# The next pair's key projection in 24 pieces inside the inverse levels of an RWKV-7 mixer

## Chip, cores and metric
One core of one Trainium2 chip runs the whole program. The metric is the device time of one launch in microseconds. The kernel before was timed in three runs; one more execution was taken with the hardware profiler.

## What is computed
Two layers of a diffusion trunk over 512 sample tokens and 128 prompt tokens, width 1024, all in float32. The change lies in the even layer's RWKV-7 mixer, which has 12 heads of 64 in six head pairs. Cut to what matters:

```python
proj = h @ P['ev_w_in'][j]
r, k, v, u = jnp.split(proj, [D_A, 2 * D_A, 3 * D_A], axis=-1)
# for each of two directions, over the tokens:
s_kk = jnp.einsum('zbhvk,zbhk->zbhv', S, kk_t)
S = (S * w_t[..., None, :] - s_kk[..., None] * (kk_t * a_t)[..., None, :]
     + v_t[..., :, None] * k_t[..., None, :])
y = jnp.einsum('zbhvk,zbhk->zbhv', S, r_t)
```

The kernel does the scan in blocks of 128 tokens. In a block the recursion is a triangular system, and the inverse of its matrix is built by doubling: levels of block size 1, 2, 4, 8, 16 and 32 inside 64x64 blocks, and a last step for the 64x64 corners.

## The kernel before
`even_heads()` runs six head pairs. Each engine has one instruction stream, written out by hand; semaphores order them. The first five pairs are one loop body, `heads(True)`, run five times (`pe.Fori(0, HP - 1)`); the sixth is `heads(False)`, a second copy of the code. In `heads(True)` the features of the next pair are made between the steps of the present one; in `heads(False)` there is no next pair.

**Tiles.** T = 640 tokens are NT = 5 blocks `g`. `h` (128 x 8 x 640) is the normed input, `win` the weights of a pair (8 chunks of 128 rows, for query, key and value). A projection is a sum over the KC = 8 chunks into `pair(q)`, two banks of PSUM: a bank holds 512 float32 columns, so the columns are split as 512 and 128.

**Inverse levels.** They are NZ = 30 rounds `q`, five blocks by six levels, and two more in which the pipeline drains. In round `q` TensorE does `correct(q)` (L851 to L867: 16 matmuls of 64x64 with 64 columns, into two banks chosen by `zbank(q)`), then `middle(q - 2)` (L869 to L880: 8 such matmuls; from block number 25 on `corner_middle`, 4 matmuls). `correct(q)` waits for the copies of rounds up to q - 2 (`upto("x_new", q - 1)`) and, from the second level on, for ScalarE's copy of the product `middle(q - 5)`. The five first rounds of a pair use a matmul with the identity (`tables`) in place of that product. VectorE takes round `q` with one predicated copy out of PSUM (L1358). ScalarE copies the middle products to SBUF (L1086).

**What rides along.** In every third round, q = 2, 5 to 23, TensorE does one whole chunk of the next pair's key projection (L914, L915, with the matmuls in L735), and VectorE does one step of the last pair's tail after its copy (L1363, L1364): four quarters of a reciprocal, a scaling, a shift, a gating and a bonus. Ahead of the first chunk TensorE takes the new weights (`take_weights`, round 2). The last matmul of the last chunk signals `e_ready`; ScalarE waits for that and for `tail_done` behind its copy u = 24, then copies the key projection to `raw` (L1005). GpSimd then forms the sum of neighbours (L1171), and VectorE the shift (L1221). Both ScalarE's later copies and TensorE's `slot_read()` after the loop stand behind it in their own streams.

**After the levels.** VectorE copies the diagonal blocks, TensorE and ScalarE make the corners, and four steps `j` over the state follow, with the rest of the next pair's projections (`FILL`) between them.

Of the kernel before, what the change touches and what calls it, by code (L numbers as in the profile page):

```python
# [27 lines left out]
KC = D // P  # L28
NS, NP = 512, 128
T = NS + NP  # L30
# [39 lines left out]
def build(nc, t):  # L70
    ctx = ExitStack()
    with ctx:
        def sb(name, shape, dt=F32):
            return ctx.enter_context(nc.sbuf_tensor(name, shape, dt))
# [6 lines left out]
        def sem(name):  # L81
            if name.startswith(("slab", "act_done", "dve_done", "pool_done", "sp_done", "pe_done", "swdma")):
                if name not in lasting:
                    lasting[name] = ctx.enter_context(nc.semaphore(name))
                return lasting[name]
            if name not in passing:
                passing[name] = scope[-1].enter_context(nc.semaphore(name))
            return passing[name]
# [11 lines left out]
        h = sb("h", [P, KC, T])  # L100
# [13 lines left out]
        def pair(q):  # L114
            return psf[:, q * 1024:q * 1024 + T]
# [500 lines left out]
        def even_heads():  # L616
# [6 lines left out]
            win = ca(KC, 3, P)  # L623
# [41 lines left out]
            Q, K, VV = 0, 1, 2  # L665
# [7 lines left out]
            with stage() as block:  # L673
# [48 lines left out]
                def _(pe):  # L722
                    HALF = ((0, HD), (HD, P))

                    def slot_read():

                        pe.wait_ge(sem("e_read"), 1).then_inc(sem("e_read"), -1)

                    def project(s, q, chunks):

                        if chunks[0] == 0 and s != K:
                            slot_read()
                        for c in chunks:
                            for a, b in halves:
                                last = pe.matmul(pair(q)[:, a:b], win[:, c, s], h[:, c, a:b], start=c == 0, stop=c == KC - 1)  # L735
                        if chunks[-1] == KC - 1:
                            last.then_inc(sem("e_ready"), 1)

                    def low_rank(s, z, q):

                        if s:
                            slot_read()
                        for a, b in halves:
                            last = pe.matmul(pair(q)[:, a:b], w2[z * HD:z * HD + HD, s], lora[z * HD:z * HD + HD, s, a:b], start=True, stop=True)
                        last.then_inc(sem("e_ready"), 1)
# [17 lines left out]
                    def take_weights():  # L763

                        pe.wait_ge(sem("win_in"), 64).then_inc(sem("win_in"), -64)  # L765
# [41 lines left out]
                    def heads(following):  # L807
# [3 lines left out]
                        n = 0  # L811
                        for tt in range(NT):
                            for z in range(2):
                                if n >= 4:
                                    pe.wait_ge(sem("mat_read"), 2).then_inc(sem("mat_read"), -2)
                                for k, src in enumerate((nb, kp)):
                                    for hh in range(2):
                                        lo, hi = hh * HD, hh * HD + HD
                                        last = pe.matmul(ps[:, 4 + (n + hh) % 4, k * 256:(k + 1) * 256], src[lo:hi, z, tt], ar[lo:hi, z, tt], start=True, stop=True)  # L819
# [6 lines left out]
                            for z in range(2):  # L826
                                pe.transpose(ps[:, tt % 2, z * P:(z + 1) * P], nb[:, z, tt], ident)
                                last = pe.transpose(ps[:, tt % 2, (2 + z) * P:(3 + z) * P], kp[:, z, tt], ident)
# [4 lines left out]
                            if tt == 1:  # L833
                                pe.wait_ge(sem("yvar_read"), 1).then_inc(sem("yvar_read"), -1)
                                for k in range(NT):
                                    last = pe.transpose(pair(1)[:, k * P:(k + 1) * P], rkv[:, VV, k * P:(k + 1) * P], ident)
# [14 lines left out]
                        def correct(q):  # L851

                            g, zb = q % NT, zbank(q)
                            upto("x_new", q - 1)
                            if q >= NT:
                                upto("yw_copied", q - NT + 1)
                            for z in range(2):
                                for hh in range(2):
                                    for k, (lo, hi) in enumerate(HALF):
                                        to, te = (lo, hi) if q >= NT else HALF[1 - k]  # L860
                                        lhs, rhs = (yw[lo:hi, g, z, hh], invT(g, z, hh, lo, hi)) if q >= NT else (eye64[lo:hi], mat[lo:hi, g, z, hh, 0, lo:hi])
                                        pe.matmul(ps[to:te, zb, slotT(z, hh):slotT(z, hh) + HD], lhs, rhs, start=True, stop=True)  # L862
                                    for k, (lo, hi) in enumerate(HALF):
                                        to, te = HALF[1 - k] if q >= NT else (lo, hi)
                                        lhs, rhs = (invT(g, z, hh, lo, hi), yw[lo:hi, g, z, hh]) if q >= NT else (mat[lo:hi, g, z, hh, 0, lo:hi], eye64[lo:hi])
                                        last = pe.matmul(ps[to:te, zb + 1, slotN(z, hh):slotN(z, hh) + HD], lhs, rhs, start=True, stop=True)  # L866
                            last.then_inc(sem("z_ready"), 1)  # L867

                        def middle(u):  # L869

                            g = u % NT
                            upto("x_new", u + 1)
                            upto("yw_copied", u - 1)
                            for z in range(2):
                                for hh in range(2):
                                    for k, (lo, hi) in enumerate(HALF):
                                        to, te = HALF[1 - k]
                                        at = (z * 2 + hh) * HD
                                        last = pe.matmul(ps[to:te, 2 + u % 2, at:at + HD], mat[lo:hi, g, z, hh, 0, lo:hi], inv(g, z, hh, lo, hi), start=True, stop=True)  # L879
                            last.then_inc(sem("yw_ready"), 1)  # L880

                        def corner_middle(u):

                            g = u % NT
                            upto("x_new", u + 1)
                            upto("yw_copied", u - 1)
                            for hh in range(2):
                                for z, (lo, hi) in enumerate(HALF):
                                    to, te = HALF[1 - z]
                                    last = pe.matmul(ps[lo:hi, 2 + u % 2, hh * HD:(hh + 1) * HD], mat[lo:hi, g, z, hh, 0, to:te], inv(g, z, hh, lo, hi), start=True, stop=True)  # L890
                            last.then_inc(sem("yw_ready"), 1)
# [11 lines left out]
                        for q in range(NZ + 2):  # L903
                            if q < NZ:
                                correct(q)
                            if 0 <= q - 2 < NZ - NT:
                                middle(q - 2)
                            elif q >= 2:
                                corner_middle(q - 2)
                            if q == 2:  # L910
                                pe.wait_ge(sem("r_copied"), 1).then_inc(sem("r_copied"), -1)
                            if following and q == 2:
                                take_weights()
                            if following and q % 3 == 2 and q < 3 * KC:  # L914
                                project(K, 0, (q // 3,))  # L915
                        if following:
                            slot_read()
                        for g in range(NT):
# [6 lines left out]
                        for j, cells in enumerate(steps):  # L925
# [5 lines left out]
                            for q, (z, tt) in enumerate(cells):  # L931
                                for hh in range(2):
                                    lo, hi = hh * HD, hh * HD + HD
                                    last = pe.matmul(ps[:, 7, q * P + lo:q * P + hi], mat[:, tt, z, hh, 0], rs[:, q, lo:hi], start=True, stop=True)
# [8 lines left out]
                            for q, (z, tt) in enumerate(cells):  # L943
                                pe.matmul(ps[:, 4, q * P:(q + 1) * P], tokm[:, tt, 2 + z], vtok[:, tt], start=True, stop=False)
                                last = pe.matmul(ps[:, 4, q * P:(q + 1) * P], tokm[:, tt, z], us[:, z, tt], start=False, stop=True)
# [4 lines left out]
                        for tt in range(NT):  # L950
                            for z in range(2):
                                pe.matmul(pair(3)[:, tt * P:(tt + 1) * P], s0[:, z, tt], ar[:, z, tt, 1], start=z == 0, stop=False)
                            for z in range(2):
# [3 lines left out]
                                for hh in range(2):  # L957
                                    lo, hi = hh * HD, hh * HD + HD
                                    last = pe.matmul(pair(3)[lo:hi, tt * P:(tt + 1) * P], vtok[:, tt, lo:hi], mat[:, tt, z, hh, 3], start=False, stop=z == 1)
# [4 lines left out]
                        for a, b in halves:  # L964
                            last = pe.matmul(pair(0)[:, a:b], wg, lora[:, 2, a:b], start=True, stop=True)
                        last.then_inc(sem("gate_ready"), 1)
                        pe.wait_ge(sem("y_sbuf"), 1).then_inc(sem("y_sbuf"), -1)
                        for a, b in halves:
                            last = pe.matmul(pair(2)[:, a:b], headones, ysb[:, a:b], start=True, stop=True)
# [20 lines left out]
                    with pe.Fori(0, HP - 1) as i:  # L990
                        heads(True)
                    heads(False)

                @block.scalar
                def _(act):
# [73 lines left out]
                    def heads(following):  # L1069
# [13 lines left out]
                        for u in range(NZ):  # L1083
                            g, w = u % NT, 4 * HD if u < NZ - NT else 2 * HD
                            act.wait_ge(sem("yw_ready"), 1).then_inc(sem("yw_ready"), -1)  # L1085
                            act.activation(yw[:, g].rearrange("p z h n -> p (z h n)")[:, 0:w], ps[:, 2 + u % 2, 0:w], ACT.Copy).then_inc(sem("yw_copied"), 1)  # L1086
                            if u == 3 * KC:
                                act.wait_ge(sem("tail_done"), 1).then_inc(sem("tail_done"), -1)
                                if following:
                                    copy_raw(K)  # L1090
# [1286 lines left out]
```

## Time and profile before

| | us |
|---|---|
| median of three runs | 2788.39 |
| lowest, highest | 2772.75, 2791.35 |
| profiled execution, its own time | 2781.73 |
| its span, first to last instruction | 2779.9 |
| TensorE matmul busy, share of the span | 2430.9, 87% |
| VectorE busy, share | 1804.9, 65% |
| ScalarE busy, share | 1262.2, 45% |
| mean granted TensorE clock | 0.909 |

The median stands for the runs; every duration below comes from the one profiled execution, which is 6.7 us shorter. In the profile PE is the matmul part of TensorE and PEld its weight loads, DVE is VectorE, ACT ScalarE, POOL GpSimd. One float32 matmul of the program appears as two weight loads and two matmul records. Ends of matmuls are modelled, so their starts are the safer reading. The granted clock is in parts of 2.4 GHz. A wait on "issue" is one for which the profile shows no semaphore.

### The profile page before, as it was taken

What the parts mean: (1) busy time and instruction counts of PE and PEld (TensorE: products, weight loads), DVE (VectorE), ACT (ScalarE), POOL (GpSimd) and SP (SyncE); (2) the same over time, 40 slices, a digit from 0 to 9 for tenths busy, and PEclk for the clock granted to TensorE, in tenths of its full rate; (3) what the DMA queues carried; (4) which work ended last, traced back from release to release, by engine and by line L of the source; (5) the groups of instructions that cost most, each with busy time, mean ns of one, the idle gap of its engine ahead of it and who ended that gap; (6) DMA issues with size and microseconds to landing.
All of it is one profiled execution on the core that took longest, in us unless ns stands there. A gap on an engine that the chain in (4) does not pass through costs nothing. (4 is left out here: it accounts for less than half of the span.)

```text
span 2779.9 us, 51370 instructions
## 1 busy us (share of the span) xinstructions
PE 2430.9 (87%) x19272; PEld 1637.1 (59%) x19272; DVE 1804.9 (65%) x2298; ACT 1262.2 (45%) x1550; POOL 157.5 (6%) x161
## 2 busy tenths in 40 slices
PE   6986988888888876949999999789986799999995
PEld 3443767676767664636666666555554566666664
DVE  1234656565555641169999999649624799999992
ACT  2111322222322220048788778520312788888881
POOL 1001000000000000000000000000000000000000
PEclk8987999899889986969999999879997899999995
DMA  8861010101010002069999999630104899999992
GB/s 314 336 249 52 4 29 3 28 3 28 3 29 3 3 4 99 2 254 370 386 387 385 386 387 386 231 125 1 61 1 167 313 378 385 387 386 386 385 338 85
DMA packets 172549, 539.30 MB, mean 194 GB/s; under 512 B 12449, under 2 KB 43809, under 8 KB 172258
## 3 DMA queue, kind: packets, MB, share of 16 engines
q1 hardware_dynamic: 165858, 514.62, 48.8%
q0 software_dynamic: 6528, 22.29, 3.4%
q8 instruction: 128, 2.10, 0.3%
q14 instruction: 35, 0.29, 0.0%
HBM read 510.28 MB, written 26.61 MB: 193 GB/s over the span
## 5 line engine op out<-in xcount | busy, mean ns | idle before, releaser
L1845 DVE TENSOR_TENSOR wl<-raw,wh 128x1024 fp32r<-128x1024 f32 x768 | 896.4, 1221 | 69.4 <-DVEq L1844 60.7
L1791 ACT ACTIVATE wh<-raw 128x1024 fp32r<-128x1024 f32 x768 | 796.6, 1058 | 199.4 <-ACTq L1790 191.9
L1728 PE MATMUL ps<-wh,xs 128*80 128x512 f32 x3072 | 846.9, 394 | 6.7 <-PEq L1723 6.7
L1728 PEld LDWEIGHTS ps<-wh,xs 128*80 128x80 f32 x3072 | 450.7, 148 | 246.6 <-issue 9.1
L1728 PE MATMUL ps<-wl,xs 128*80 128x512 f32 x1536 | 477.8, 392 | 0.0
L1728 PEld LDWEIGHTS ps<-wl,xs 128*80 128x80 f32 x1536 | 228.0, 148 | 127.8 <-issue 1.4
L1358 DVE COPY_PREDICATED wk<-m,ps 128x512 f32<-128x512 uint8 x180 | 130.9, 732 | 111.8 <-DVEq L1357 111.4
L735 PE MATMUL ps<-h,wk 128*128 128x512 f32 (+1 forms) x576 | 188.5, 471 | 11.2 <-PEq L765 11.2
L1086 ACT ACTIVATE wk<-ps 128x256 f32<-128x256 f32 (+1 forms) x180 | 65.3, 365 | 204.5 <-ACTq L1085 204.5
L735 PEld LDWEIGHTS ps<-h,wk 128*128 128x128 f32 x576 | 99.6, 204 | 91.7 <-issue 88.9
L1953 PE MATMUL ps<-h,wk 128*128 128x128 f32 (+1 forms) x512 | 141.4, 438 | 10.6 <-PEq L1983 9.4
L1953 PEld LDWEIGHTS ps<-h,wk 128*128 128x128 f32 x512 | 78.3, 192 | 73.8 <-issue 73.8
L862 PE MATMUL ps<-wk 64*64 64x64 f32 x2400 | 108.7, 226 | 5.8 <-PEq L848 3.6
L879 PE MATMUL ps<-wk 64*64 64x64 f32 x2400 | 100.7, 219 | 14.2 <-issue 14.0
L866 PE MATMUL ps<-wk 64*64 64x64 f32 x2400 | 103.3, 222 | 6.5 <-issue 6.3
L2187 DVE SCALAR_TENSOR_TENSOR wk<-wk 128x670 f32<-128x670 f32 x116 | 96.4, 915 | 0.4 <-DVEq L2181 0.4
L1352 DVE TENSOR_TENSOR wk<-ps,tables 128x512 f32<-128x512 f32 x120 | 74.9, 684 | 32.1 <-DVEq L1351 32.1
L879 PEld LDWEIGHTS ps<-wk 64*64 64x64 f32 x2400 | 86.1, 135 | 16.1 <-issue 16.1
L1705 POOL DMA_INDIRECT ysum<-rows,idx x32 | 50.8, 1586 | 786.7 <-POOLq L1703 786.7
L862 PEld LDWEIGHTS ps<-wk 64*64 64x64 f32 x2400 | 86.5, 134 | 12.7 <-issue 7.7
L819 PE MATMUL ps<-wk 64*128 64x256 f32 x480 | 71.5, 433 | 24.4 <-PEq L810 22.9
L866 PEld LDWEIGHTS ps<-wk 64*64 64x64 f32 x2400 | 86.2, 136 | 7.7 <-issue 7.5
(280 smaller groups left out, 2807.9 us busy)
## 6 DMA issues: line engine op xcount, KB each, us to landing
raw<-in_moe_w_gate SPq DMA_DIRECT2D x64, 2048.0 KB, 10.2
raw<-in_moe_w_up SPq DMA_DIRECT2D x64, 2048.0 KB
raw<-in_moe_w_down SPq DMA_DIRECT2D x64, 2048.0 KB, 12.7
wk<-in_mod_w SPq DMA_DIRECT2D x24, 2048.0 KB, 10.2
wk<-in_ev_w_in SPq DMA_DIRECT2D x18, 512.0 KB, 5.5
wk<-in_od_w_in SPq DMA_DIRECT2D x4, 2048.0 KB, 16.2
ysum<-raw SPq DMA_DIRECT2D x10, 512.0 KB, 16.8
hrow<-rows SPq DMA_DIRECT2D x10, 512.0 KB, 4.7
```

What stands on the lines that cost most here:

```text
L735: last = pe.matmul(pair(q)[:, a:b], win[:, c, s], h[:, c, a:b], start=c == 0, stop=c == KC - 1)
L819: last = pe.matmul(ps[:, 4 + (n + hh) % 4, k * 256:(k + 1) * 256], src[lo:hi, z, tt], ar[lo:hi, z, tt], start=True, stop=True)
L862: pe.matmul(ps[to:te, zb, slotT(z, hh):slotT(z, hh) + HD], lhs, rhs, start=True, stop=True)
L866: last = pe.matmul(ps[to:te, zb + 1, slotN(z, hh):slotN(z, hh) + HD], lhs, rhs, start=True, stop=True)
L879: last = pe.matmul(ps[to:te, 2 + u % 2, at:at + HD], mat[lo:hi, g, z, hh, 0, lo:hi], inv(g, z, hh, lo, hi), start=True, stop=True)
L1352: dve.tensor_tensor(mat[:, tt, z, hh].rearrange("p k n -> p (k n)"), ps[:, 4 + n % 4], tri[:, z], ALU.mult).then_inc(sem("mat_read"), 1)
L1358: dve.copy_predicated(xx[:, g].rearrange("p z k h n -> p z k (h n)"), bcast(lv[:, q // NT], 2, 2), ps[:, zbank(q):zbank(q) + 2, 0:4 * HD]. ...
L1728: last = pe.matmul(ps[0:CAP, b0 + k], lhs[:, xk, c, :], w[:, s, a:b], start=c == 0 and xk == 0 and w is wh, stop=c == KC - 1 and xk == 1)
L1791: act.activation(wh[:, n % SPLIT], raw[:, n // 4 % RAW, n % 4], ACT.Copy).then_inc(sem("high_ready"), 1)
L1845: dve.tensor_tensor(wl[:, n % SPLIT], raw[:, n // 4 % RAW, n % 4], wh[:, n % SPLIT].bitcast(F32), ALU.subtract).then_inc(sem("low_ready"), 1)
L1953: last = pe.matmul(pair(q)[:, a:b], win[:, m // 4, c, m % 4 * P:(m % 4 + 1) * P], h[:, c, a:b], start=c == 0, stop=c == KC - 1)
L2187: dve.scalar_tensor_tensor(to, src, cw[:, c, k:k + 1], to, ALU.mult, ALU.add).then_inc(sem("tap"), 1)
```

## The change
The key projection inside the levels is cut into 24 pieces, three a chunk: columns 0 to 256, 256 to 512 and 512 to 640. One piece is done in each round from q = 2 to q = 25, at the place where a whole chunk stood in every third round. The first two pieces share a bank, so only the first opens the sum there. ScalarE's wait and copy of the key projection move from behind its copy u = 24 to behind u = 25. Nothing else is changed: VectorE's tail steps stay in every third round, and the first pair's projection ahead of the loop stays whole.

```diff
+                    def key_part(n):
+
+                        c, (a, b) = n // 3, ((0, 256), (256, NS), (NS, T))[n % 3]
+                        last = pe.matmul(pair(0)[:, a:b], win[:, c, K], h[:, c, a:b], start=c == 0 and a in (0, NS), stop=c == KC - 1 and b in (NS, T))
+                        if n == 3 * KC - 1:
+                            last.then_inc(sem("e_ready"), 1)
...
                             if following and q == 2:
                                 take_weights()
-                            if following and q % 3 == 2 and q < 3 * KC:
-                                project(K, 0, (q // 3,))
+                            if following and 2 <= q < 3 * KC + 2:
+                                key_part(q - 2)
...
-                            if u == 3 * KC:
+                            if u == 3 * KC + 1:
                                 act.wait_ge(sem("tail_done"), 1).then_inc(sem("tail_done"), -1)
                                 if following:
                                     copy_raw(K)
```

## Rows read from the trace of the kernel before

**Rows 1.** The page, costliest groups: line, operation, count | busy us, mean ns | idle.
```profile
L735 PE MATMUL ps<-h,wk 128*128 128x512 f32 (+1 forms) x576 | 188.5, 471 | 11.2 <-PEq L765 11.2
L862 PE MATMUL ps<-wk 64*64 64x64 f32 x2400 | 108.7, 226 | 5.8 <-PEq L848 3.6
```

**Rows 2.** Windows: levels of pair three, stage behind it, the same of pair four.
```profile
core 0: us, PE busy (x) PEld busy (x) DVE busy (x) ACT busy (x) POOL busy (x), PEclk, DMA share, GB/s
567.63:612.40 44.77, 39.73 (x1378) 33.12 (x1370) 29.64 (x41) 10.68 (x29) 1.56 (x3) 1.00 0.02 4
...
612.40:703.05 90.65, 78.73 (x550) 56.30 (x548) 50.95 (x99) 28.32 (x49) 5.44 (x7) 0.89 0.09 22
746.50:843.62 97.12, 84.73 (x550) 59.88 (x548) 50.95 (x99) 28.39 (x49) 5.44 (x7) 0.82 0.08 21
```

**Rows 3.** Line L1358, rounds 2 to 26 of pairs one to six.
```profile
L1358 DVE COPY_PREDICATED wk<-m,ps x25: 725/733/747, 299.1 to 335.0; 128x512 f32<-128x512 uint8 x25
...
L1358 DVE COPY_PREDICATED wk<-m,ps x25: 723/734/742, 432.7 to 470.2; 128x512 f32<-128x512 uint8 x25
...
L1358 DVE COPY_PREDICATED wk<-m,ps x25: 723/733/740, 569.4 to 606.7; 128x512 f32<-128x512 uint8 x25
...
L1358 DVE COPY_PREDICATED wk<-m,ps x25: 723/734/745, 704.8 to 741.4; 128x512 f32<-128x512 uint8 x25
...
L1358 DVE COPY_PREDICATED wk<-m,ps x25: 724/733/744, 845.4 to 882.7; 128x512 f32<-128x512 uint8 x25
...
L1358 DVE COPY_PREDICATED wk<-m,ps x25: 709/734/743, 980.5 to 1017.2; 128x512 f32<-128x512 uint8 x25
```

**Rows 4.** TensorE's waits, levels of pair three, then of pair six.
```profile
PE ps L879 <- issue: 2.8, 3, 1.5
...
PE ps L866 <- issue: 6.1, 4, 1.9
PE ps L879 <- issue: 2.8, 2, 1.7
```

**Rows 5.** DMA queues in the levels of pair three.
```profile
q8 instruction: 11, 0.18, 1.7%
```

**Rows 6.** Timeline of VectorE: rounds of pair three, then of pair six.
```profile
577.47 0.74 DVE L1358 COPY_PREDICATED wk<-m,ps 128x512 f32<-128x512 uint8 x1 [0.18 <-DVEq L1357]
578.41 0.72 DVE L1358 COPY_PREDICATED wk<-m,ps 128x512 f32<-128x512 uint8 x1 [0.20 <-DVEq L1357]
...
584.04 0.73 DVE L1358 COPY_PREDICATED wk<-m,ps 128x512 f32<-128x512 uint8 x1 [0.40 <-DVEq L1357]
...
586.42 0.73 DVE L1358 COPY_PREDICATED wk<-m,ps 128x512 f32<-128x512 uint8 x1 [0.62 <-DVEq L1357]
587.33 0.73 DVE L1358 COPY_PREDICATED wk<-m,ps 128x512 f32<-128x512 uint8 x1 [0.18 <-DVEq L1357]
...
980.46 0.74 DVE L1358 COPY_PREDICATED wk<-m,ps 128x512 f32<-128x512 uint8 x1 [0.19 <-DVEq L1357]
...
982.49 1.34 DVE L1358 COPY_PREDICATED wk<-m,ps 128x512 f32<-128x512 uint8 x2 [0.26 <-DVEq L1357]
984.23 0.74 DVE L1358 COPY_PREDICATED wk<-m,ps 128x512 f32<-128x512 uint8 x1 [0.40 <-DVEq L1357]
```

**Rows 7.** Timeline of TensorE: two chunks of a later projection, then one in the levels.
```profile
520.25 2.33 PE L735 MATMUL ps<-h,wk 128*128 128x512 f32 x8
522.42 0.39 PE L801 MATMUL ps<-wk 128*128 128x128 f32 x2
...
584.26 1.35 PE L735 MATMUL ps<-h,wk 128*128 128x512 f32 x4
585.54 0.27 PE L862 MATMUL ps<-wk 64*64 64x64 f32 x2
```

**Rows 8.** Timeline, pair three: the key copy and what stands behind it.
```profile
608.90 0.70 ACT L1005 ACTIVATE x<-ps 128x640 f32<-128x640 f32 x1
...
609.89 1.25 POOL L1171 TENSOR_TENSOR x<-x 128x638 f32<-128x638 f32 x1 [65.31 <-POOLq L1170]
...
615.58 0.82 DVE L1221 SCALAR_TENSOR_TENSOR x<-x 128x640 f32<-128x640 f32 x1 [0.44 <-DVEq L1220]
```

## Prediction
> **What bounds the kernel now.** I started with the page's costliest groups, to see what the edited lines are worth: the projection's matmuls (L735) are 188.5 us over all three projections of all six pairs, the correction matmuls L862, with L866 and L879 like them, about 100 us each [rows 1]. So the edit moves a third of a small group about, inside a loop that three other groups fill, and what matters is what that loop waits for. Second, the windows by stage: the inverse levels of the third head pair take 44.77 us with TensorE busy for 39.73 of them and VectorE for 29.64, at a granted clock of 1.00, the 2.4 GHz level [rows 2]. TensorE is the tighter engine, but 5 us are open. Third, the predicated copies, one in each round, because they beat the time of the loop: their starts from round 2 to round 26 enclose exactly the eight groups of three rounds into which the eight chunks of the key projection fall. The five pairs that carry a projection need 35.9, 37.5, 37.3, 36.6 and 37.3 us for the eight groups, mean 36.9, or 4.62 a group; the sixth pair, in which nothing is projected, needs 36.7 [rows 3]. That is the row to dwell on: eight chunks of matmuls are present in one and absent in the other, and the time is the same.
>
> Two things explain it. In the sixth pair TensorE waits on "issue", that is, on nothing the profile shows but its own instructions: 6.1 us at L866 and 2.8 us at L879, single waits up to 1.9 us; in the third pair the largest such entry is 2.8 us, in three waits [rows 4]. In the window of the third pair the instruction queue brought 11 packets of together 0.18 MB, 16 KB each [rows 5], against 1378 matmul and 1370 weight-load records [rows 2], so some 250 records a packet. A group without a projection has 3 x 96 = 288 records (24 matmuls a round, each two weight loads and two matmuls; 2400 records of L862 are 16 in each of 150 rounds [rows 1], the five rounds of each pair that read the tables being grouped apart), with one 296. Eight groups are 2304 or 2368 records, 9.2 or 9.5 packets, and 36.7 and 36.9 us are 4.0 and 3.9 us a packet. I read this as a supply of instructions with a period near 3.9 us a packet, behind which the loop lags when the array works faster than that, and which a chunk now and then hides. It is an inference from two averages, and a rival below does without it.
>
> **What one switch costs.** The undisturbed rounds, read off the starts of the copies: a plain round is 578.41 - 577.47 = 0.94 us or 587.33 - 586.42 = 0.91, so 0.93, and a round with a whole chunk 586.42 - 584.04 = 2.38 [rows 6]. The chunk adds 1.45. Its columns cost less: in a stage where 128-row matmuls stand on both sides, two chunks run from 520.25 to 522.42, 2.17, or 1.08 each [rows 7]. The other 0.37 is what it costs to go from the 64x64 matmuls to a 128x128 one and back. Part is seen directly: one chunk starts at 584.26 and the next 64x64 matmul at 585.54, 1.28 later and not 1.08 [rows 7]; the rest, 0.17, is ahead of the chunk, where the middle product can't run beside the next correction as it does in a plain round.
> The Trainium skill, "TensorEngine Tiling (Array Packing)", section Tiling Modes, states that changing the tiling mode, as against the tile, drains TensorE. By that rule every piece pays the drain whatever its width, and the sum would be the one below; if the gap were only a price of long matmuls, a piece of half the columns would pay less and the sum would be near no change. The row of 1.28 against 1.08 agrees with the rule but shows one width alone.
>
> **The change, part by part.**
> (1) Matmuls: the columns stay (640 a chunk); a chunk is three matmuls in place of two, so 8 more a pair, 32 more records. In columns that is nothing, and in instructions 32 / 250 of a packet, 0.5 us a pair if supply binds. Free while the array binds, as it will by (2).
> (2) Switches: 24 a pair in place of 8, each 0.37 by the row, bounds 0 (the piece slips into waiting that is there anyway) and 0.37; a price above that would need something that a short matmul does and a long one doesn't, for which no row speaks. I take 0.37, since the drain has nothing to do with width. A group is then 3 x 0.93 + 1.08 + 3 x 0.37 = 4.98 us of undisturbed work, against 2.79 + 1.08 + 0.37 = 4.24 today. +0.74 a group, x 8 groups x 5 pairs = +29.6 us.
> (3) Stalls that this hides: today the eight groups take 36.9 where 8 x 4.24 = 33.9 would do, so 3.0 us a pair is stall. With 4.98 a group the array asks for 2400 / 250 = 9.6 packets in 39.8 us, 4.15 us each, slower than the 3.9 they come at, so most stalls should be covered. Bounds: all 3.0 gone, or all kept. I keep a quarter, 0.75, because single waits were up to 1.5 us and short pieces let the sequencer run ahead less than a whole chunk did. The pair becomes 39.8 + 0.75 = 40.6 against 36.9: +3.7, and x 5 = +18 us. With all stalls gone it is (39.8 - 36.9) x 5 = +14.6, with all kept +29.6.
> (4) VectorE: its tail steps stay in every third round. Without a projection a tail round is 982.49 - 980.46 = 2.03 us, with the copy of 0.74 and a reciprocal in it [rows 6]; a new tail round on TensorE, with 256 columns at 1.08 x 256 / 640 = 0.43, is 0.93 + 0.43 + 0.37 = 1.73. The copy after the tail comes 0.3 late, but the correction that reads it is two rounds on, over a microsecond later, and VectorE's fastest group, the sixth pair's first, is 984.23 - 980.46 = 3.77 [rows 6], below 4.98. Cost nothing; if the slack weren't there, 0.3 x 8 x 5 = 12 us.
> (5) The key projection ends in round 25 and not 23, and ScalarE's wait and copy of it stand behind the copy of round u = 25 and not 24. What is queued behind that wait is the copy for u = 26, whose reader stands two rounds later; ScalarE needs 0.70 for the key copy [rows 8]. Behind it come GpSimd's neighbour sum, at 609.89 today, 1.25 us and two small copies long, and VectorE's shift, which starts at 615.58 only, after the block copies [rows 8]. So some 3.5 us of cover for a delay of some 1 us: nothing. If the cover were gone, 1 x 5 = 5 us.
> (6) SP's loads are untouched: the weights are taken in round 2 as before. The sixth pair has no projection and doesn't change, nor does the first, straight projection ahead of the loop.
> (7) The stage behind has a granted clock of its own, 0.89 in one pair and 0.82 in another, and takes 90.65 and 97.12 us [rows 2]. The edit may tip it either way in a pair; I put nothing in the sum and 6 us in the range.
>
> **Sum.** The profiled execution took 2781.73 us (span 2779.9); with +18 it is 2800. The median of the three runs, 2788.39, is 6.7 us higher, so as a median I say 2806, +0.65%.
>
> **The rivals.**
> *All stalls stay* (slower by over 1%). The waits on "issue" are events of fixed length, and pieces of 0.43 us cover them no better than plain rounds do: 29.6 us, 2818. For it: single waits of 1.5 us and more, which no piece covers; the whole chunk gave the sequencer 1.28 us at a stretch. Against it: the sixth pair, which has the same time with fewer matmuls, as a supply period would have it. With the drift of the clock in (7) it ends between 2812 and 2824.
> The Trainium skill, "Runtime: NRT & Kernel Launch", section Instruction fetch mechanics, says that crossing a 16 KB block of instructions is mostly hidden. By that, the stalls would have another cause, nothing would say that slower rounds cover them, and the time would be this rival's. The waits of the sixth pair [rows 4] speak against it here.
> *The switch is hidden, near no change.* The averages [rows 3] say that a chunk is free today, being done while TensorE waits for instructions. If supply, and not the array, still sets the pace, the eight groups take 9.6 packets x 3.9 = 37.4, +0.5 a pair, +3 us, 2791. It needs the switch to cost under 0.1 us, against the 0.2 seen directly [rows 7].
> *Faster.* The 0.37 belongs to the long chunk and to its place beside VectorE's tail: in plain rounds a piece would fill TensorE's wait for the copy, and a group would fall to 2.79 + 1.08 = 3.87 us, above the 3.77 that VectorE needs. That gives back the stalls too: (3.87 - 4.62) x 8 x 5 = -30 us, 2758. It decides from a switch below 3.0 / 16 = 0.19 us, the point at which 16 switches a pair cost what the stalls give. Against it: TensorE issues without a wait across the plain rounds, the copy of 577.47 to 578.41 being 0.94 apart with VectorE only 0.74 busy [rows 6].
> *It doesn't do what it says*: a piece held up by its place behind the middle product would move, not vanish; no other time follows than the ones above.
>
> **Chances.** Forecast (2795 to 2812) 0.55; all stalls stay 0.22; near no change 0.15; faster 0.04, of which most is under 1%; a time between or beyond them 0.04. For 8 in 10 I go from 2788 to 2824, which leaves out the faster rival and a part of no change. About 1%, 28 us, is what a measurement can tell from no change; by it: faster 0.03, within 0.75, slower 0.22.
>
> **What would show it.** Right: in the five pairs the 25 copies from round 2 to 26 take 39 to 42 us and not 36 to 37.5; rounds with a 256 piece are near 1.7 us, with the 128 piece near 1.5; from the start of a 256 piece to the next 64x64 matmul about 0.63 us, columns 0.43 and 0.2 on top; waits on "issue" within the groups fall below 1 us a pair; the sixth pair and the stages between stay. Wrong: 36 to 38 us for the eight groups (supply or hiding), below 36 (faster), above 42 (a price of a piece that I took to be independent of width, or kept stalls), or a late VectorE shift behind a late key copy.

## The result and the profile after
The changed kernel takes 2792.91 us (median of 16 runs) against 2785.49 for the kernel before, ratio 1.0033, 95% interval 1.0019 to 1.0047: about 9 us slower by the ratio, where I had said 18; the two medians alone are 7.4 us apart. One run of the changed kernel took 9212 us and is left out of the ratio. The two profiled spans, 2788.9 and 2779.9 us, are 9.0 us apart.

First the copies of rounds 2 to 26, which answer to [rows 3]; line L1358 is L1365 now. Pairs one to five:
```profile
L1365 DVE COPY_PREDICATED wk<-m,ps x25: 725/729/737, 301.0 to 340.6; 128x512 f32<-128x512 uint8 x25
...
L1365 DVE COPY_PREDICATED wk<-m,ps x25: 724/729/737, 434.7 to 475.2; 128x512 f32<-128x512 uint8 x25
...
L1365 DVE COPY_PREDICATED wk<-m,ps x25: 723/729/735, 574.8 to 615.5; 128x512 f32<-128x512 uint8 x25
...
L1365 DVE COPY_PREDICATED wk<-m,ps x25: 725/728/737, 714.7 to 755.1; 128x512 f32<-128x512 uint8 x25
...
L1365 DVE COPY_PREDICATED wk<-m,ps x25: 724/728/737, 856.0 to 895.6; 128x512 f32<-128x512 uint8 x25
```
The eight groups take 39.6, 40.5, 40.7, 40.4 and 39.6 us, mean 40.2 against 36.9. That is +3.2 a pair, +16 us over five.

Then the four copies of rounds 26 to 29 of pair three, before and after, and behind each ScalarE's first corner copy (L1093 before, L1100 after), which marks the end of the levels:
```profile
L1358 DVE COPY_PREDICATED wk<-m,ps x4: 724/729/737, 606.7 to 611.3; 128x512 f32<-128x512 uint8 x4
...
613.58 0.27 ACT L1093 ACTIVATE wk<-ps 64x128 f32<-64x128 f32 x1
```
```profile
L1365 DVE COPY_PREDICATED wk<-m,ps x4: 725/738/751, 615.5 to 618.8; 128x512 f32<-128x512 uint8 x4
...
620.79 0.27 ACT L1100 ACTIVATE wk<-ps 64x128 f32<-64x128 f32 x1
```
Rounds 26 to 29, in which no piece stands in either kernel, fall from 4.6 to 3.3 us in this pair. What they lose is one wait of TensorE for instructions, in the kernel before:
```profile
607.92 0.39 PE L879 MATMUL ps<-wk 64*64 64x64 f32 x7 [1.52 <-issue]
```
In the changed kernel no wait on issue stands there. This is most of what the forecast had too much.

The rounds themselves, VectorE's timeline in pair three, to be read with [rows 6]:
```profile
580.87 0.73 DVE L1365 COPY_PREDICATED wk<-m,ps 128x512 f32<-128x512 uint8 x1 [0.77 <-DVEq L1364]
581.49 1.13 DVE L1300 RECIPROCAL x<-x 128x160 f32<-128x160 f32 x1
582.88 0.73 DVE L1365 COPY_PREDICATED wk<-m,ps 128x512 f32<-128x512 uint8 x1 [0.26 <-DVEq L1364]
584.31 0.73 DVE L1365 COPY_PREDICATED wk<-m,ps 128x512 f32<-128x512 uint8 x1 [0.70 <-DVEq L1364]
585.82 0.73 DVE L1365 COPY_PREDICATED wk<-m,ps 128x512 f32<-128x512 uint8 x1 [0.78 <-DVEq L1364]
```
Starts 2.01, 1.43 and 1.51 apart: a group of 4.95 us, and it repeats to within 0.03 in 37 of the 40 groups; the other three hold a wait at round 3. The tail step makes the copy after it late (2.01, not 1.73) and the next one early, so VectorE costs nothing, as worked out. TensorE's timeline, two pieces and what follows each, to be read with [rows 7]:
```profile
579.58 0.49 PE L742 MATMUL ps<-h,wk 128*128 128x128 f32 x2
580.00 0.27 PE L869 MATMUL ps<-wk 64*64 64x64 f32 x2
...
581.09 0.70 PE L742 MATMUL ps<-h,wk 128*128 128x256 f32 x2
```
The next 64x64 matmul after the second starts at 581.72. So 0.42 us for 128 columns and 0.63 for 256, where the columns are 0.22 and 0.43: 0.20 on top of either, and 0.20 on the whole chunk of [rows 7]. So over these three widths the price of leaving the full array doesn't depend on width. That agrees with the rule of the Trainium skill ("TensorEngine Tiling (Array Packing)", section Tiling Modes) that the prediction weighed: a change of tiling mode drains the engine. From the group, 4.95 - 2.79 - 1.08 = 1.08, a switch there and back is 0.36.

TensorE's waits in the levels of pair three (line, cause, us in total, times, longest), to be read with [rows 4]:
```profile
PE ps L897 <- PEq L855: 0.9, 2, 0.6
PE ps L869 <- PEq L855: 0.9, 3, 0.6
PE ps L886 <- issue: 0.9, 1, 0.9
```
One wait on "issue" is left, at round 3, where [rows 4] had three of 2.8 us together, and a fourth of 0.9 stood behind round 29. The entries at L855 are waits for copies, 0.6 us at the longest. The windows by stage, to be read with [rows 2]:
```profile
573.05:619.80 46.75, 44.19 (x1394) 35.66 (x1386) 29.44 (x41) 11.32 (x30) 1.56 (x3) 1.00 0.02 4
619.80:712.93 93.13, 81.83 (x546) 58.05 (x548) 51.05 (x99) 27.81 (x47) 5.44 (x7) 0.85 0.09 22
```
TensorE is busy for 44.19 of 46.75 us, and the stage behind keeps a clock between the two that pairs three and four had before. The key copy and its followers, to be read with [rows 8]:
```profile
616.72 0.70 ACT L1012 ACTIVATE x<-ps 128x640 f32<-128x640 f32 x1
...
617.72 1.25 POOL L1178 TENSOR_TENSOR x<-x 128x638 f32<-128x638 f32 x1 [67.88 <-POOLq L1177]
```
They are as hidden as expected: GpSimd is done at 619.45, VectorE turns to the next pair with L1202 at 622.36, and its shift (L1228 now) starts at 623.11.

### The profile page after: what moved, and what is told of

It reads as the page before. It is cut to its first block and busy times, and to the rows that moved or that the text cites. A ratio compares the mean times of both kernels' runs of the same rounds, so it can differ in the third digit from the quotient of the medians.

```text
span 2788.9 us, 51530 instructions
## 1 busy us (share of the span) xinstructions
PE 2453.8 (88%) x19352; PEld 1646.2 (59%) x19352; DVE 1805.6 (65%) x2298; ACT 1266.6 (45%) x1550; POOL 158.8 (6%) x161
## 5 line engine op out<-in xcount | busy, mean ns | idle before, releaser
L1365 DVE COPY_PREDICATED wk<-m,ps 128x512 f32<-128x512 uint8 x180 | 130.4, 729 | 122.7 <-DVEq L1364 122.3
L1093 ACT ACTIVATE wk<-ps 128x256 f32<-128x256 f32 (+1 forms) x180 | 65.7, 365 | 212.2 <-ACTq L1092 212.2
L735 PE MATMUL ps<-h,wk 128*128 128x512 f32 (+1 forms) x416 | 137.9, 485 | 10.5 <-PEq L772 10.5
L1960 PEld LDWEIGHTS ps<-h,wk 128*128 128x128 f32 x512 | 78.7, 193 | 74.4 <-issue 74.4
L735 PEld LDWEIGHTS ps<-h,wk 128*128 128x128 f32 x416 | 73.9, 213 | 71.1 <-issue 71.0
L869 PE MATMUL ps<-wk 64*64 64x64 f32 x2400 | 103.7, 224 | 4.4 <-PEq L855 3.4
L873 PE MATMUL ps<-wk 64*64 64x64 f32 x2400 | 102.8, 224 | 4.7 <-issue 4.7
L869 PEld LDWEIGHTS ps<-wk 64*64 64x64 f32 x2400 | 83.0, 134 | 34.2 <-issue 29.3
L886 PE MATMUL ps<-wk 64*64 64x64 f32 x2400 | 97.3, 218 | 6.1 <-issue 6.1
L886 PEld LDWEIGHTS ps<-wk 64*64 64x64 f32 x2400 | 84.4, 135 | 6.6 <-issue 6.6
L1469 PE MATMUL ps<-mix,wk 128*128 128x512 f32 (+1 forms) x256 | 73.6, 448 | 15.7 <-PEq L1464 15.7
```

What stands on the lines that cost most here:

```text
L1365: dve.copy_predicated(xx[:, g].rearrange("p z k h n -> p z k (h n)"), bcast(lv[:, q // NT], 2, 2), ps[:, zbank(q):zbank(q) + 2, 0:4 * HD]. ...
L1469: last = pe.matmul(pair(m % 3)[:, a:b], w_sb[:, m // 2, c, m % 2 * P:(m % 2 + 1) * P], mix[:, (c + 1) % HP if c < HP else c, a:b], start=c ...
L1960: last = pe.matmul(pair(q)[:, a:b], win[:, m // 4, c, m % 4 * P:(m % 4 + 1) * P], h[:, c, a:b], start=c == 0, stop=c == KC - 1)
```

## The experiments
All times of the levels below are means over the looped pairs one to five of one profile each, from the starts of the copies and of ScalarE's first corner copy. The ratio is taken over the runs of each kernel and not from its profile. Theory S, in the expectations, is the supply of instructions; theory A is the array with stalls of fixed length.

| kernel | rounds 2-26 | 26-29 | 29 to corner | round 0 to corner | ratio to before (95%) |
|---|---|---|---|---|---|
| before | 36.9 | 4.1 | 2.3 | 45.1 | 1 |
| changed | 40.2 | 3.3 | 2.0 | 47.2 | 1.0033 (1.0019-1.0047) |
| e1 block behind | 37.0 | 5.0 | 12.6 | 56.3 | 1.0203 (1.0149-1.0257) |
| e2 two slots | 38.0 | 3.3 | 2.6 | 45.6 | 1.0047 (1.0021-1.0074) |
| e3 three in one | 39.3 | 5.3 | 2.4 | 48.8 | 1.0050 (1.0029-1.0072) |
| e6 more columns | 41.4 | 4.4 | 2.2 | 49.6 | 1.0100 (1.0067-1.0132) |
| e7 pieces early | 38.4 | 4.3 | 2.2 | 48.2 | 1.0067 (1.0043-1.0091) |
| e4 wide first | 37.1 | 4.0 | 2.0 | 44.9 | 0.9997 (0.9975-1.0019) |
| e5 pieces, wide | 39.4 | 3.3 | 2.0 | 46.5 | 1.0001 (0.9982-1.0020) |
| e8 two slots, wide | 37.1 | 3.5 | 2.0 | 44.4 | 0.9996 (0.9979-1.0012) |
| e9 padding in body | 37.8 | 4.4 | 2.3 | 46.4 | 1.0198 (1.0164-1.0232) |
| e10 padding in front | 37.2 | 4.3 | 2.2 | 45.4 | 1.0035 (1.0012-1.0058) |

**e1: no projection in the levels.**
```diff
-                            if following and q % 3 == 2 and q < 3 * KC:
-                                project(K, 0, (q // 3,))
                         if following:
+                            project(K, 0, range(KC))
                             slot_read()
```
with ScalarE's `tail_done` wait and key copy behind its last product copy.

> The key projection is taken out of the levels and done as one block behind round 31, eight chunks with one switch; the computation is the same. Theory S (instruction supply sets the pace of the levels: one 16 KB packet per about 3.9 to 4.0 us, whatever the array does below that): the eight groups of rounds 2 to 26 in the five looped pairs stay near 36.5 us, as in the sixth pair, and the block of 8.7 us comes on top, some +9 us a pair, +40 to +45 us in all. Theory A (array and VectorE set the pace, stalls on issue are a fixed 3.0 us a pair): the groups fall to VectorE's 3.77 each plus the stalls, 33 us, and the whole gets +5 us a pair, +25 to +28 us.

Measured: ratio 1.0203, +57 us; the eight groups take 37.0 us with no chunk in them. TensorE's waits in the levels of its pair three:
```profile
PE ps L862 <- issue: 5.0, 3, 2.3
PE ps L866 <- issue: 4.8, 3, 2.2
PE ps L879 <- issue: 4.2, 3, 1.5
```
14 us of the levels are waits for instructions. So in the kernel before the chunks were done inside such waits and cost next to nothing; taking them out gives nothing back. Theory A falls. The total was expected at +40 to +45 us and is 12 higher: the block lengthens the stretch from round 29 to the corners by 10.3 us a pair and not 8.7, for ScalarE now also copies the key projection ahead of the first corner copy, and rounds 26 to 29 take 0.8 more.

That these waits follow the fetching can be seen in the sixth pair of the kernel before: three windows of 0.2 us with 82 GB/s in each, which is one packet of 16 KB, then three matmuls.
```profile
1004.80:1005.00 0.20, 0.20 (x16) 0.20 (x14) 0.08 (x2) 0.03 (x1) 0.00 (x0) 1.00 0.43 82
1009.60:1009.80 0.20, 0.20 (x27) 0.20 (x21) 0.20 (x1) 0.01 (x1) 0.00 (x0) 1.00 0.29 82
1013.60:1013.80 0.20, 0.20 (x20) 0.20 (x11) 0.20 (x1) 0.20 (x1) 0.00 (x0) 1.00 0.42 82
...
1007.68 0.27 PE L866 MATMUL ps<-wk 64*64 64x64 f32 x2 [1.38 <-issue]
...
1012.06 0.34 PE L879 MATMUL ps<-wk 64*64 64x64 f32 x5 [1.66 <-issue]
...
1016.55 0.27 PE L866 MATMUL ps<-wk 64*64 64x64 f32 x1 [1.89 <-issue]
```
Each wait ends 2.5 to 3.0 us after the packet moves (1004.8 to 1007.68, 1009.6 to 1012.06, 1013.6 to 1016.55), and the next packet moves 1.9 and 1.5 us after that. Together the packets are 4.8 and 4.0 us apart, near the 4 us a packet of the prediction.

**e2: two slots a chunk.**
```diff
-                                project(K, 0, (q // 3,))
+                                key_half(q // 3, 0)
+                            if following and q % 3 == 0 and 3 <= q <= 3 * KC:
+                                key_half(q // 3 - 1, 1)
```
`key_half(c, k)` is the matmul of chunk c over `halves[k]`.

> The same two matmuls a chunk as in the kernel before, but the one of 512 columns in rounds 2, 5, 8 and so on and the one of 128 columns in the round behind it: 16 switches a pair in place of 8, not one instruction more. Theory S: the array needs 2.79 + 1.08 + 2 x 0.36 = 4.6 us a group, no more than supply already takes, so the eight groups stay within 0.5 us of 36.9, the total within 3 us of the kernel before. Theory A with fixed stalls: each extra switch costs 0.37, groups near 39.9, +15 us in all.

Measured: the groups 38.0, +1.0 a pair where 0.5 at most was expected, rounds 26 to 29 -0.8, round 0 to corner +0.5. Undisturbed groups stand at 4.59, the array's sum. In the levels 8 more switches of 0.36 cost 0.5 and not 2.9 us: the price of a switch is mostly met by waits that go. Five pairs make +2.6 us; the ratio of 1.0047 says +6 to +21, against the 3 us expected. That gap isn't explained: in the profile it lies outside the levels, 2.8 us ahead of the first pair and 4.2 in the five stages behind the looped pairs.

**e3: the instructions of the change without its switches.** Against the changed kernel, cut:
```diff
-                            if following and 2 <= q < 3 * KC + 2:
-                                key_part(q - 2)
+                            if following and q % 3 == 2 and q < 3 * KC:
+                                for n in range(q - 2, q + 1):
+                                    key_part(n)
...
-                            if u == 3 * KC + 1:
+                            if u == 3 * KC:
```

> The three pieces of a chunk (256, 256 and 128 columns) one behind the other in every third round, where the whole chunk stood: the instructions of the change without its switches. Theory S: four records more a group of about 308 instructions, +0.06 us a group, eight groups near 37.4 us, +2 to +3 us in all. Theory A: nothing, 36.9. If the pieces themselves were what costs (short matmuls), the groups would go to 39.6 as in the changed kernel, +10 us.

Measured: +14 us by the ratio, the groups 39.3, where theory S had 37.4 and theory A 36.9. The groups are near the 39.6 of the expectation's third case. VectorE's timeline of its pair three shows that the short matmuls themselves aren't it, for a group without a wait is 593.51 - 589.26 = 4.25 us, as with whole chunks:
```profile
589.26 0.73 DVE L1366 COPY_PREDICATED wk<-m,ps 128x512 f32<-128x512 uint8 x1 [0.16 <-DVEq L1365]
...
593.51 0.72 DVE L1366 COPY_PREDICATED wk<-m,ps 128x512 f32<-128x512 uint8 x1 [0.20 <-DVEq L1365]
```
It is waits, among them these two, in rounds 23 and 29:
```profile
PE ps L886 <- issue: 2.9, 3, 1.3
PE ps L869 <- issue: 2.0, 2, 1.8
...
619.03 0.33 PE L886 MATMUL ps<-wk 64*64 64x64 f32 x3 [0.99 <-issue]
...
627.97 0.27 PE L869 MATMUL ps<-wk 64*64 64x64 f32 x1 [1.76 <-issue]
```
TensorE issues the same instructions in the levels of this kernel and of the changed one; only where the pieces stand differs. (ScalarE's key copy is one round earlier here, but these are waits on issue.) In pair three one has 4.9 us of waits on issue and 5.0 us in rounds 26 to 29, the other 0.9 and 3.3, and behind round 25 TensorE's code is the same. So what changes the rounds behind the last piece is how the time before them was spent. From round 0 to the corners e3, with 16 switches a pair fewer, even takes 1.6 us longer than the change.

**e6: more columns in the same places.** The kernel before, with
```diff
                             if following and q % 3 == 2 and q < 3 * KC:
-                                project(K, 0, (q // 3,))
+                                pe.matmul(pair(0)[:, 0:NS], win[:, q // 3, K], h[:, q // 3, 0:NS], start=q == 2, stop=False)
+                                project(K, 0, (q // 3,), True)
```
where the `True` lets the chunk's 512 columns add to what stands in the bank.

> The kernel before with the 512 columns of every chunk done twice inside the levels (so the key projection of the sample tokens is doubled in pairs two to six): 0.87 us more array work a group, one matmul and no switch more. Theory S: array 4.24 + 0.87 = 5.11 us a group is slower than supply, so the eight groups take 40.9 us with hardly a wait on issue in them, and rounds 26 to 29 behind them take 3.3 us as in the changed kernel and not 3.8 to 4.6. If instead it is the spreading of the pieces that takes the stalls away, they stay here: eight groups near 43.9 and 3.8 to 4.6 behind.

Measured: the groups 41.4, of which 5.09 each is the array; they are within 0.7 us of the array's time, as theory S has it. Behind them not: rounds 26 to 29 take 4.1, 5.1, 5.3, 4.1 and 3.3 us. Slow groups alone don't do it. Its last long round is 23 and the changed kernel's is 25, which the next run takes up.

**e7: the pieces two rounds earlier.**
```diff
-                            if following and q == 2:
+                            if following and q == 0:
                                 take_weights()
-                            if following and 2 <= q < 3 * KC + 2:
-                                key_part(q - 2)
+                            if following and 0 <= q < 3 * KC:
+                                key_part(q)
...
-                            if u == 3 * KC + 1:
+                            if u == 3 * KC:
```

> The changed kernel with its 24 pieces in rounds 0 to 23 and not 2 to 25; not an instruction more or less. The array's sum is the same. If the slow rounds leave a lead of fetched instructions that the fast rounds behind them use up, that lead now has to last for two more fast rounds: a wait on issue of 0.5 to 1.5 us comes back between round 24 and the corners, and the one at round 3 goes, so the total stays within 5 us of the changed kernel. If the waits behind round 26 went for another reason, none comes back, and the total is 3 to 5 us below the changed kernel.

Measured: the waits come back. Rounds 26 to 29 take 4.3 us in place of 3.3, and in pair three:
```profile
629.69 0.27 PE L869 MATMUL ps<-wk 64*64 64x64 f32 x1 [1.13 <-issue]
```
Round 0 to corner is 48.2, +1.0 a pair over the changed kernel, of which the first two rounds hold 1.5 and the groups, with 22 pieces left in them, give some back. The wait at round 3 is gone, but in pairs two and four the first two rounds take 4.4 us and not 2.5. The total is 9 us over the changed kernel by the ratios, more than the 5 I allowed; the levels hold 5 of it.

**e4 and e5: 120 instructions fewer a pair.** In rounds 0 to 4 eight of the matmuls with the identity become two of 256 columns. Only the new lines are shown; the loop behind them leaves those eight out:
```diff
+                            if q < NT:
+                                for k, (lo, hi) in enumerate(HALF):
+                                    to, te = HALF[1 - k]
+                                    pe.matmul(ps[to:te, zb, 0:4 * HD].rearrange("p (z h n) -> p z h n", z=2, h=2), eye64[lo:hi], mat[lo:hi, g, :, :, 0, lo:hi], start=True, stop=True)
```

> The kernel before, with the eight matmuls of 64 columns against the identity in each of rounds 0 to 4 done as two of 256 columns: the same columns and the same result, 120 instructions a pair fewer (six matmuls of four instructions in five rounds), in all six pairs. Supply theory: a packet of 256 instructions is worth 4.0 us, so up to 1.9 us a pair, 9 to 11 us faster in all, ratio near 0.9965, seen as shorter rounds 3 to 12. If the array or VectorE sets the pace: no change, ratio 1.000.

> The changed kernel with the same 120 instructions fewer a pair. Its rounds stand at the array's pace (4.95 us a group), with one wait of 0.6 to 0.9 us on issue at round 3 in three of five pairs. Supply theory: only that wait can go, and the sixth pair gains 1 to 2 us; 3 to 5 us faster than the changed kernel, ratio to the kernel before near 1.0015 to 1.002. If fewer instructions help everywhere alike, it gains as much as the other one, 10 us.

Measured: 0.9997 for the first, levels -0.3 us a pair. An even supply of 4 us a packet would have given 1.9, so as a rule of averages it falls. What happened instead is in its pair three:
```profile
604.83 0.72 DVE L1362 COPY_PREDICATED wk<-m,ps 128x512 f32<-128x512 uint8 x1 [0.20 <-DVEq L1361]
...
608.98 0.73 DVE L1362 COPY_PREDICATED wk<-m,ps 128x512 f32<-128x512 uint8 x1 [1.96 <-DVEq L1361]
```
This is rounds 17 and 18, 4.15 us apart. In the kernel before, the large gap of pair three, 3.58, stood between rounds 8 and 9 (578.41 to 581.99), and there is none between 17 and 18. The wait wasn't shortened, it went elsewhere. The second kernel, whose array sets the pace, lost its one wait at round 3 and has a ratio of 1.0001; its levels are 0.7 us a pair below the changed kernel's, 3.4 us, near what was expected, while the ratios differ by 9 us, with intervals too wide to tell these apart.

**e8: two slots, 120 instructions fewer.** The edits of e2 and e4 together.

> The run with two slots (512 columns, then 128 in the next round) with 120 instructions fewer a pair. Supply theory: its groups stand at 4.59, the array's own sum, with stalls in the first groups alone, so it gains less than the whole chunks do: levels 0.5 to 1 us a pair shorter than without, ratio to the kernel before 1.000 to 1.003.

Measured: levels 1.2 us a pair below e2, a little more than expected and the lowest of all, and a ratio of 0.9996 (0.9979 to 1.0012). It can't be told from the kernel before, and nothing here beats that.

**e9 and e10: only the position of the code.**
```diff
+                        for n in range(24):
+                            pe.matmul(ps[:, 7, 0:16], headones, ident[:, 0:16], start=True, stop=True)
                         pe.wait_ge(sem("feat_ready"), 1).then_inc(sem("feat_ready"), -1)
```
in the first; in the second the same loop once, ahead of `pe.Fori(0, HP - 1)`.

> The kernel before with 24 matmuls of 16 columns (96 instructions) more at the head of each pair, where TensorE waits some 4 us for VectorE anyway; the result is the same. Theory C (each change of packet exposes a wait unless a chunk lies in the packet just used; a group of 304 instructions against packets of 256 moves the change by 48 instructions a group): the large wait of 1.2 to 1.5 us that stands at round 9 in pairs two to five of the kernel before comes about two groups sooner, at rounds 3 to 4, as it came at rounds 17 to 18 when 120 instructions were taken out. The total moves by less than 8 us. Theory P (the large wait belongs to round 9 for another reason, such as a transfer or VectorE's step there): it stays at round 9.

> The same 96 instructions once, ahead of the loop over the pairs, so that the loop body itself is as in the kernel before, only 96 instructions further on. If packets are cut at fixed places of the program, the large wait moves in all looped pairs as in the run with the padding in the body, to rounds 3 to 4; if they are cut anew from the head of the loop at each pass, it stays at round 9 in pairs two to five.

Measured: in both, the large gap stands between rounds 20 and 21 in all looped pairs, 3.4 to 4.3 us, and none at rounds 8 to 9. For pair three of the first:
```profile
635.16 0.72 DVE L1360 COPY_PREDICATED wk<-m,ps 128x512 f32<-128x512 uint8 x1 [0.20 <-DVEq L1359]
...
639.41 0.73 DVE L1360 COPY_PREDICATED wk<-m,ps 128x512 f32<-128x512 uint8 x1 [2.83 <-DVEq L1359]
```
It doesn't belong to round 9; theory P falls. It also isn't at rounds 3 to 4, where I had put it. By the figures of the expectation, 304 instructions a group and 256 a packet, a like position comes back from there after 304 / 48 = 6.3 packets, which is 5.3 groups or 16 rounds: near rounds 19 to 20. That estimate fits roughly, but it was made afterwards. That padding ahead of the loop does the same as padding in it says that packets are cut at fixed places of the program. I also expected the padding of e9 to be covered and the total to move by less than 8 us. It adds 55 us: at the head of the six pairs it runs for 7.5 to 10.4 us, 58 together (last section), while the levels changed by 1.3 a pair. And the +10 us of e10's ratio are the padding too, done once, and not the new position of the code, whose levels are 0.3 us a pair longer:
```profile
275.14 10.26 PE L991 MATMUL ps<-cst 128*128 128x16 f32 x48
```

## Why the prediction was right or wrong
**Bound, and what a switch costs: right.** A group without waits was put at 4.98 us and is 4.95; the switch at 0.37 and is 0.36, with pieces of 256 and 128 columns as with those of 512 and 128 (e2). The rounds of 1.73 and 1.5 are there, once VectorE's tail round is averaged with the one behind it.
**Part (3), what the stalls give back: the step that failed.** It counted only rounds 2 to 26. There it was near: a residue of 0.75 us a pair was kept and 40.2 - 39.6 = 0.6 measured, +16 us where I had +18. But the 25 rounds weren't the whole of the levels. Behind the last chunk stood a wait of up to 1.5 us, which I had in hand: it is the longest of the entry in [rows 4]. I left these rounds out of the sum without a reason, and they gave back 4.15 - 3.27 = 0.88 us a pair between rounds 26 and 29 and 2.31 - 1.98 = 0.33 from there to the corners: 1.2 us, x 5 = -6 us. 16 - 6 = +10 for the levels, beside 9.0 between the spans and 9 by the ratio. The low bound of part (3), +14.6, was too high by the same amount.
Part (3) also called all of the 3.0 us a pair stall. In rounds 2 to 26 of pair three that is 37.3 - 33.9 = 3.4 us, of which TensorE's waits on issue are 1.5 in the kernel before:
```profile
PE ps L879 <- issue: 1.2, 2, 0.9
PE ps L862 <- issue: 0.3, 1, 0.3
```
The rest stands in rounds that take longer with TensorE shown busy. It went as well, for the groups are at 4.95, but what it was stays open.
**Why they gave it back.** Shown: the waits on issue come behind the arrival of packets; with the same instructions, where the pieces stand decides whether there is a wait behind round 26 (e3 against the change); with the long rounds ended two rounds sooner it returns (e7, where the new weights are also taken two rounds sooner and ScalarE's key copy stands one round sooner). I read it as a lead in fetched instructions that the long rounds leave and the short ones use up. Not shown directly: how many instructions lie ready at round 26, which no view holds. e3's extra 3.6 us a pair, for 32 instructions, is larger than any rule here gives.
**The supply as a steady 3.9 us a packet** held as a reading of the time before (e1) and not as a price of an instruction: e3 costs seven times what it gives, e4 saves a seventh. What fits e4, e9, e10 and the kernel before together is that a packet used up in plain rounds alone, in 2.4 us, exposes a wait of about 1 us or more, and one with a chunk in it, 3.9 us, 0.6 us or less. This is reasoned from where the gaps stand, and not shown.
**Parts (1), (4), (5), (6): right.** Instructions, VectorE, the later key copy and the loads cost nothing that shows in the changed kernel. Of the instructions that holds, as (1) said, while the array binds: in e3 the same 32 go with 3.6 us a pair. **Part (7):** from the first corner copy to the next pair's round 0, the five stages sum to 455.7 us in both profiles. The sixth pair, whose TensorE code is unchanged, is 1.2 us shorter from round 0 to the corners, which one profile can't tell from chance; 10.2 - 1.2 = 9.0 is the difference of the spans, as what stands ahead of the first pair (+1.9) and behind the last (-1.8) cancels.
**The rivals.** "All stalls stay" and "faster" are refuted by the groups of 4.95 with hardly a wait. "The switch is hidden" is refuted for 24 pieces and half true for 16: in e2 the eight more switches cost 0.5 us a pair.

## What to carry to other kernels
An engine that waits for its own instructions can do some extra work for nothing, and then gives nothing back when the work is taken out (36.9 us with the chunks, 37.0 without): compare a stretch with and without the work, if the trace has both, before pricing it. When a change slows a stretch that was stalling, count the stalls that it ends to the end of the stage and not to the end of the edited rounds. Pieces of a full-array matmul among 64x64 ones paid 0.36 us each at 2.4 GHz for every width tried; no cutting tried here beat the whole chunks.

## What the runs showed of the hardware
Twenty-four float32 matmuls of 128x128 weights and only 16 columns took 10.42 us at half the clock, in a place where the engine had been waiting. The timeline, then the window, of the padded kernel e9:
```profile
718.59 10.42 PE L810 MATMUL ps<-cst 128*128 128x16 f32 x48 [4.30 <-issue]
...
718.59:728.90 10.31, 10.31 (x48) 10.31 (x48) 0.05 (x1) 0.00 (x0) 0.00 (x0) 0.50 0.66 170
```
That is 217 ns for each of 48 records, with the weight loads busy throughout. I read it as the loads setting the pace and not the columns: the 512 + 128 columns of a whole chunk take 1.08 us at full clock, so 24 matmuls of 16 columns would be 0.65 us by their columns, or 1.3 at half the clock. The busy DMA isn't the cause, for in the first pair the same padding takes 10.2 us at a clock of 0.50 with a DMA share of 0.04, and in the sixth, at a mean clock of 0.71, it takes 7.5.

The 4.30 us ahead of it are a wait on issue at the head of the loop body. It is 3.7 to 4.3 us in pairs two to five, absent in the first and 0.5 in the sixth, which stands behind the loop. In the kernel before, TensorE is idle for 4.0 to 5.5 us at the same place in pairs two to five, and the trace puts that down to VectorE's features. That a wait for instructions lies under it there is likely from this, but not seen. Work put at the head of a loop body isn't covered by a wait there if that wait is already one for instructions.
